# The first two weight tiles behind each norm run on chunks without rstd

### Which function is being tuned?

```python
def adaln(x, w, shift, scale):      # rmsnorm, then scale and shift from the modulation
    return rmsnorm(x, w) * (1 + scale) + shift
def hybrid_layer(xs, cs, c, c_ctx, ...):
    sh1x, sc1x, g1x, sh2x, sc2x, g2x = modulation(c, w_mod, b_mod)
    ux = adaln(xs, norm1_w, sh1x, sc1x) @ w_in        # the same for the context, cs
    pool_x = pool_mixer(ux[..., :o_ssd], ...)         # moving mean minus the value
    # state-space mixer, attention over context and latents
    mix_x = jnp.concatenate([pool_x, ssd_x, attn_x], axis=-1) @ w_out
    xs = xs + g1x * mix_x
    xs = xs + g2x * swiglu(adaln(xs, norm2_w, sh2x, sc2x), w1, w3, w2)
```

### Which lines change?

The chunks are scaled by the gain alone and split as soon as the residual is complete, and the first two tiles behind each norm run on them, one after the other, with the matmuls of the norm's sum and spread between their chunks (the modulation's at the first norm). Their results are multiplied by rstd as they leave PSUM; behind the second norms the shift goes through the matmul as two more columns and is added afterwards, and behind the first norms the two tiles feed the pool mixer, where a constant cancels. ScalarE and VectorE normalize the chunks meanwhile, in place, and the third and fourth tile run on them, the fourth three chunks behind the third. The third tile's own weight buffers go. The order of the projection's tiles is changed (one gate tile now third); squares are all summed on GpSimd, at the first norm on TensorE per token block; the modulation's scale comes first and its shift second, and part 4 is made on TensorE among tiles 4 to 7. All token blocks are loaded at the start, ahead of the vector rows. The core of the diff:

```diff
-FEAT_COLS = (0, 128, 512, 640, 768, 896, 256, 384)
+FEAT_COLS = (0, 128, 256, 512, 640, 768, 896, 384)
+Z_TILES = (2, 7)
+XBC0 = 3
...
+        ORDER = (1, 0, 4, 2, 3) + tuple(range(5, DEPTH * N_MOD))
+        turn_of = {q: k for k, q in enumerate(ORDER)}
+        ON_PE = 3
...
+        steps_before = {n: [(4, 2 * (n - 4)), (4, 2 * (n - 4) + 1)] for n in range(4, 8)}
...
+            def scaled_hi(n, j, sp_):
+                for a, b in sp_:
+                    ins = act.activation(h_hi[:, j, a:b], x_res[:, j, a:b], ACT.Copy,
+                                         scale=gain[n // 2][:, n % 2, 0 if a == CTX else 1, j:j + 1])
+                ins.then_inc(xp_hi_ready, 1)
...
+            def first_gate(l, sp_):
+                act.wait_ge(pair_free[0], pair_use(up_base[l][0]) + 1)
+                for a, b in sp_:
+                    g = 0 if a == CTX else 1
+                    ins = act.activation(silu_a[:, a:b], silu_a[:, a:b], ACT.Silu, bias=shift_out[:, 0, g:g + 1])
+                ins.then_inc(first_silu, 1)
...
-            for t in range(2):
+            for t in range(TT):
                 load_tokens(t)
...
+            def norm(l, which, sp_, first):
+                n = 2 * l + which
...
+                def chunk(j):
                     act.wait_ge(t_ready, n * INCS["t_ready"] + j + 1)
                     for a, b in sp_:
                         g = 0 if a == CTX else 1
                         m = own.mark(act.activation(nrm[:, j % 2, a:b], nrm[:, j % 2, a:b], ACT.Identity,
                                                     bias=mods[l][:, 3 * which, g, j:j + 1], scale=gain[l][:, which, g, j:j + 1]))
                     act.wait_ge(s_act, m)
+                    if j < KC - 1:
+                        act.wait_ge(xp_used, n * INCS["xp_used"] + j + 1)
+                    else:
+                        act.wait_ge(tile_done, first + 2)
                     act.activation(h_hi[:, j, r0:T], nrm[:, j % 2, r0:T], ACT.Copy).then_inc(h_hi_ready, 1)
-                split_third_hi(next_tile + 2, which)
+                if n:
+                    split_hi(first + 1)
+                    mean_root(n, r0)
+                act.wait_ge(rstd_pe, n * INCS["rstd_pe"] + 1)
+                act.activation(rstd_all[:, r0:T].rearrange("p (b n) -> p b n", b=2), rstd_view(r0), ACT.Copy).then_inc(rstd_out, 1)
+                split_hi(first + 2)
+                if n == 0:
+                    mod_rows_out(ORDER[1])
+                    act.wait_ge(mods_ready, 2 * 2)
+                chunk(0)
+                if which:
+                    first_gate(l, sp_)
+                chunk(1)
+                chunk(2)
+                split_hi(first + 3)
+                for j in range(3, KC):
+                    chunk(j)
...
+            def scaled_lo(n, j, sp_):
+                dve.wait_ge(xp_hi_ready, n * INCS["xp_hi_ready"] + j + 1)
+                for a, b in sp_:
+                    ins = dve.scalar_tensor_tensor(h_lo[:, j, a:b], x_res[:, j, a:b], gain[n // 2][:, n % 2, 0 if a == CTX else 1, j:j + 1],
+                                                   as_f32(h_hi[:, j, a:b]), ALU.mult, ALU.subtract)
+                ins.then_inc(xp_lo_ready, 1)
...
+            def pool_in(l, ft, N):
+                dve.wait_ge(tile_done, N + 1)
+                for a, b in spans(l):
+                    to = PC0 if a < CTX else PL0
+                    ins = dve.tensor_tensor(pool_u[:, ft, to:to + b - a], bank_of(ft, a, b, l < DEPTH - 1), rstd_all[:, a:b], ALU.mult)
+                ins.then_inc(pair_free[ft], 1)
+            def times_rstd(l, p, dst, N):
+                r0 = lat0(l)
+                dve.wait_ge(tile_done, N + 1)
+                dve.tensor_copy(shift_out[:, p, :], half_banks(l, p, T, T + 2))
+                return dve.tensor_tensor(dst, half_banks(l, p, r0, T), rstd_all[:, r0:T], ALU.mult)
+            def first_product(l, sp_):
+                dve.wait_ge(first_silu, l + 1)
+                for a, b in sp_:
+                    g = 0 if a == CTX else 1
+                    ins = dve.scalar_tensor_tensor(g_f[:, 0, a:b], g_f[:, 0, a:b], shift_out[:, 1, g:g + 1], silu_a[:, a:b], ALU.add, ALU.mult)
+                ins.then_inc(pair_free[1], 1)
+            def norm(l, which, sp_, first):
                 n = 2 * l + which
                 r0 = sp_[0][0]
-                if n:
-                    split_lo(next_tile + 1)
-                    root_inverse(n, r0)
-                dve.wait_ge(rstd_pe, n * INCS["rstd_pe"] + 1)
...
                 def low(j):
                     dve.wait_ge(h_hi_ready, n * INCS["h_hi_ready"] + j + 1)
                     dve.tensor_tensor(h_lo[:, j, r0:T], nrm[:, j % 2, r0:T], as_f32(h_hi[:, j, r0:T]), ALU.subtract)\
                         .then_inc(h_lo_ready, 1)
-                for j in range(KC):
+                def times(j):
                     if j >= 2:
-                        low(j - 2)
                         dve.wait_ge(h_lo_ready, n * KC + j - 1)
-                    dve.tensor_tensor(nrm[:, j % 2, r0:T].rearrange("p (b n) -> p b n", b=2),
-                                      x_res[:, j, r0:T].rearrange("p (b n) -> p b n", b=2), rstd_view(r0), ALU.mult).then_inc(t_ready, 1)
-                low(KC - 2)
-                low(KC - 1)
-                split_third_lo(next_tile + 2, which)
+                    dve.tensor_tensor(nrm[:, j % 2, r0:T], x_res[:, j, r0:T], rstd_all[:, r0:T], ALU.mult).then_inc(t_ready, 1)
+                if n:
+                    split_lo(first + 1)
+                    root_inverse(n, r0)
+                dve.wait_ge(rstd_out, n * INCS["rstd_out"] + 1)
+                times(0)
+                times(1)
+                if which:
+                    times_rstd(l, 0, silu_a[:, r0:T], first).then_inc(pair_free[0], 1)
+                else:
+                    pool_in(l, 0, first)
+                split_lo(first + 2)
+                if n == 0:
+                    mod_bias(0, 0)
+                low(0)
+                times(2)
+                low(1)
+                times(3)
+                if which:
+                    link(times_rstd(l, 1, g_f[:, 0, r0:T], first + 1))
+                else:
+                    pool_in(l, 1, first + 1)
+                low(2)
+                split_lo(first + 3)
+                times(4)
+                low(3)
+                times(5)
+                if which:
+                    first_product(l, sp_)
+                low(4)
+                times(6)
+                low(5)
+                times(7)
+                low(6)
+                low(7)
...
+            def weight_ready(n, i=0):
+                pe.wait_ge(lo_ready, i * 4 + (n + 1))
+                if pair_use(n) > 0 or i > 0:
+                    pe.wait_ge(pair_free[n % 2], i * 2 + pair_use(n))
+            def products(n, k, x_hi, x_lo, sp_, first, last, to):
+                p, w = n % 2, slice(k * P, (k + 1) * P)
+                for q, (ws, xs) in enumerate(((w_hi[p], x_hi), (w_hi[p], x_lo), (w_lo[p], x_hi))):
+                    for a, b in sp_:
+                        ins = pe.matmul(to(p, a, b), ws[:, w], xs(k, a, b), start=(first and q == 0), stop=(last and q == 2))
+                return ins
+            def dense(n, x_hi, x_lo, n_k, sp_, i=0, chunk_ready=None, to=None, after=(), used=None):
+                weight_ready(n, i)
                 for k in range(n_k):
                     if chunk_ready is not None:
                         pe.wait_ge(chunk_ready[0], chunk_ready[1] + k + 1)
-                    w = slice(k * P, (k + 1) * P)
-                    for n, sp_ in zip(tiles, spans_):
-                        p = n % 2
-                        hi, lo = (w_hi[p], w_lo[p]) if third is None else (w3_hi[third], w3_lo[third])
-                        for q, (ws, xs) in enumerate(((hi, x_hi), (hi, x_lo), (lo, x_hi))):
-                            for a, b in sp_:
-                                ins = pe.matmul(bank_of(p, a, b, sp_[0][0] == 0), ws[:, w], xs(k, a, b), start=(k == 0 and q == 0),
-                                                stop=(k == n_k - 1 and q == 2))
-                        if k == n_k - 1:
-                            ins.then_inc(tile_done, 1)
+                    ins = products(n, k, x_hi, x_lo, sp_, k == 0, k == n_k - 1, to or (lambda p, a, b: bank_of(p, a, b, sp_[0][0] == 0)))
+                    if k == n_k - 1:
+                        ins.then_inc(tile_done, 1)
+                    elif used is not None:
+                        ins.then_inc(used, 1)
+                    for at, work in after:
+                        if at == k:
+                            work()
+            LAG = 3
+            def dense_lagged(n, x_hi, x_lo, spans_, chunk_ready):
+                weight_ready(n)
+                for k in range(KC + LAG):
+                    if k == LAG:
+                        weight_ready(n + 1)
+                    for tile, kk, sp_ in ((n, k, spans_[0]), (n + 1, k - LAG, spans_[1])):
```

(77 more changed lines are left out.)

321 lines of the change are left out of this document (171 added, 150 removed).

### What did one profiled run look like?

The page is one execution under the profiler, slowest core; times in us unless marked ns, Lnnn a source line. Parts: engine busy times, 40 slices in busy tenths (PEclk is TensorE's granted clock), DMA queues, the critical chain, the costliest instruction groups (busy, mean ns, idle before and its releaser), DMA issues.

```text
span 1671.9 us, 22011 instructions
## 1 busy us (share of the span) xinstructions
PE 1556.5 (93%) x8966; PEld 1401.3 (84%) x8966; DVE 883.4 (53%) x1148; ACT 569.1 (34%) x849; POOL 154.3 (9%) x156
## 2 busy tenths in 40 slices
PE   4899978899899999999999989997888999999999
PEld 2799857688899999999999978895776888888887
DVE  2586775775754554555544347447574433333333
ACT  3633445532522211222122235254553432222222
POOL 0220144001000000000000023014201000000000
PEclk9899999999899999999999999998999999999999
DMA  8535101033233333333332121320003233333322
GB/s 317 168 110 153 51 1 33 32 93 110 71 119 126 126 125 126 126 126 123 126 104 70 54 78 49 86 76 1 1 26 89 66 98 101 88 99 91 100 78 86
DMA packets 203434, 154.71 MB, mean 93 GB/s; under 512 B 8596, under 2 KB 189660, under 8 KB 203228
## 3 DMA queue, kind: packets, MB, share of 16 engines
q1 hardware_dynamic: 201916, 148.85, 28.8%
q10 hardware_dynamic: 1440, 4.78, 0.8%
HBM read 151.52 MB, written 2.10 MB: 92 GB/s over the span
## 4 chain that ended last, share of the span: by engine, by line
PE 82%; DVE 9%; ACT 4%; issue 2%; DMA 2%; POOL 0%; SPq 0%; ACTq 0%; DVEq 0%
PE banks L1586 68%; PE banks L1662 6%; DVE mod_sum L1130 2%; PE banks L1812 1%; PE banks L1779 1%; DVE neg_max L1399 1%; DMA x_in<-in_x_dram 1%; PE banks L1688 1%; PE banks L1756 1%; ACT nrm L811 1%; DMA mod_ring<-in_w_mod_dram 1%; PE banks L1562 1%; PE banks L1793 1%; PE banks L1525 1%; ACT h_hi L814 1%
## 5 line engine op out<-in xcount | busy, mean ns | idle before, releaser
L1586 PE MATMUL banks<-h_hi,w_hi 128*128 128x384 f32 (+1 forms) x1472 | 443.9, 358 | 24.8 <-DVE h_lo L1165 17.6
L1586 PE MATMUL banks<-h_lo,w_hi 128*128 128x384 f32 (+1 forms) x1472 | 440.7, 356 | 0.0
L1586 PE MATMUL banks<-h_hi,w_lo 128*128 128x384 f32 (+1 forms) x1472 | 440.4, 355 | 0.0
L1102 DVE TENSOR_TENSOR w_lo<-raw,w_hi 128x1056 fp32r<-128x1056 f32 x180 | 237.4, 1319 | 297.9 <-ACT w_hi L771 297.1
L1586 PEld LDWEIGHTS banks<-h_hi,w_hi 128*128 128x128 f32 x1472 | 271.4, 190 | 52.3 <-issue 27.0
L1586 PEld LDWEIGHTS banks<-h_lo,w_hi 128*128 128x128 f32 x1472 | 272.6, 190 | 19.0
L1586 PEld LDWEIGHTS banks<-h_hi,w_lo 128*128 128x128 f32 x1472 | 272.0, 189 | 19.3
L771 ACT ACTIVATE w_hi<-raw 128x1056 fp32r<-128x1056 f32 x180 | 193.9, 1078 | 247.5 <-PE banks L1586 223.7
L1130 DVE SCALAR_TENSOR_TENSOR mod_sum<-mod_ring,cond,mod_sum 128x1024 f32<-128x1024 f32 x140 | 180.1, 1328 | 1.4
L1586 PE MATMUL banks<-g_hi,w_hi 128*128 128x384 f32 (+1 forms) x528 | 159.9, 357 | 0.0
L1586 PE MATMUL banks<-g_hi,w_lo 128*128 128x384 f32 (+1 forms) x528 | 159.3, 356 | 0.0
(11 more groups left out here) (195 smaller groups left out, 1606.6 us busy)
## 6 DMA issues: line engine op xcount, KB each, us to landing
raw<-in_w_dram SPq DMA_DIRECT2D x120, 512.0 KB, 3.8
mod_ring<-in_w_mod_dram SPq DMA_DIRECT2D x96, 512.0 KB, 4.8
raw<-in_w_in_dram SPq DMA_DIRECT2D x32, 512.0 KB, 4.1
raw<-in_w_out_dram SPq DMA_DIRECT2D x16, 512.0 KB, 3.6
raw<-in_w_dram SPq DMA_DIRECT2D x16, 384.0 KB, 3.0
x_in<-in_x_dram ACTq DMA_DIRECT2D x4, 512.0 KB, 15.0
out_dram<-x_out SPq DMA_DIRECT2D x8, 256.0 KB, 2.3
inv_n<-in_count_dram ACTq DMA_DIRECT2D x4, 400.0 KB, 3.0
```

Of the source, the lines that this page charges most:

```text
L1102: dve.tensor_tensor(w_lo[n % 2][:, :], raw[n % 4][:, :], as_f32(w_hi[n % 2][:, :]), ALU.subtract).then_inc(lo_ready, 1)
L1586: ins = pe.matmul(bank_of(p, a, b, sp_[0][0] == 0), ws[:, w], xs(k, a, b), start=(k == 0 and q == 0), stop=(k == n_k - 1 and q == 2))
```

### How long did it take before?

| what | before |
|---|---|
| median time, 3 runs | 1672.77 us (1670.51 to 1678.27) |
| profiled execution | 1673.69 us, span 1671.9 us |
| TensorE busy | 1556.5 us (93%) |
| VectorE busy | 883.4 us (53%) |
| ScalarE busy | 569.1 us (34%) |
| GpSimd busy | 154.3 us (9%) |
| TensorE busy, 0 to 54 us (start and first norm) | 24.00 us, granted clock 0.88 |
| TensorE busy, 414 to 461 us (layer 1, second norm) | 37.62 us, granted clock 0.85 |
| TensorE busy, 991.5 to 1021.5 us (layer 2, first norm) | 19.04 us, granted clock 0.77 |
| TensorE busy, 1285.4 to 1309.5 us (layer 2, second norm) | 16.48 us, granted clock 0.79 |

### What did the forecast say?

TensorE was taken to set the time, 1556.5 of the 1671.9 us span. Gains of 6 + 6 + 4 at three norms and 7 at the start, less 1.5, gave 21.5 us and 1651 us, range 1638 to 1665.

### Faster or slower?

The kernel needs nearly the same time, 0.46% less.

The changed kernel takes 1668.27 us (median of 7 runs, 1664.56 to 1670.13), the kernel before 1678.11 us beside it (7 runs, 1670.51 to 1678.88). The ratio is 0.9954 with an interval of 0.9935 to 0.9973, so the change wins 7.7 us of 1678 (4.5 to 10.9). The forecast was 21.5 us of gain and 1651 us, with a range that ends at 1665. Runs of one kernel lie apart with the mean granted clock: the changed kernel took 1664.56 us at 0.983 and 1670.13 us at 0.977.

What follows compares the result with a forecast made beforehand.

Steps and rivals of the forecast that it cites:

- start, to the end of the fourth tile: At the kernel's start: dense work begins near 36 us instead of 53.8, tiles stretch somewhat, 7 us won.
- part 4 of the modulation on TensorE: Eight modulation steps moved to TensorE were to cost 3.5 us.
- output projection, layer 1: VectorE, relieved of the modulation steps in the output projection, was to give back 2 us.
- layer 1, second norm: TensorE's 13.5 us gap goes except about 3.5; four tiles end near 43 us instead of 49, 6 us won.
- layer 2, first norm: The same head start at the second layer's first norm, likewise 6 us won.
- layer 2, second norm: The same head start at the second layer's last norm, 4 us won.
- dense starts near 36 ... 7 us won: At the start only one modulation is needed first and token loads issue at once; chunks and second modulation stretch tiles.
- what the head start is worth at the later norms: At the last three norms the next tile starts at once on chunks times gain: 6, 6 and 4 us won.
- the last norm: At the second layer's last norm the head start was to win 4 us.
- the product that frees the bank pair: Behind the norm it comes after the sixth multiply, near 30 us, while TensorE wants the fourth tile near 24.
- The way to slower that was named: VectorE's chain holds tiles three and four at every norm, clock falls, token blocks delayed: 1685 us; chance of slower 0.03.

### Why was the prediction wrong?

**The outcome and its main cause.** The change makes the kernel faster, by 7.7 us and not by 21.5. What was to be won at the last three norms came nearly as forecast (12.4 of 16 us). What was to be won at the start turned into a loss: dense work begins 12.0 us sooner (41.78 against 53.81 us), yet the fourth tile ends 1.4 us later (91.5 against 90.1 us) and the token blocks begin 6.1 us later (130.81 against 124.70 us). The cause is work that the change puts into TensorE's own chain there (with one of eight matmuls in its sums of squares, dense work began 6.35 us sooner), and a shift of the modulation that comes last (made earlier, it brought the fourth tile 5.4 us forward). Three edits that touch only this stage (these two, and most of the steps of modulation part 4 cut to 8 columns) together brought the gain over the kernel before to 19.6 us (14.6 to 24.5); the cuts in the sums and in part 4 leave work out that the result needs.

| step of the sum | forecast | measured by the two traces |
|---|---|---|
| start, to the end of the fourth tile | 7 us won | 1.4 us lost |
| part 4 of the modulation on TensorE | 3.5 us lost | 4.7 us lost, fifth tile to token blocks (3.9 are its four pairs of steps) |
| token blocks and mixer, layer 1 | nothing | 2.1 us lost |
| output projection, layer 1 | 2 us won | 1.5 us won |
| layer 1, second norm | 6 us won | 5.7 us won |
| layer 2, first norm | 6 us won | 5.6 us won |
| layer 2, second norm | 4 us won | 1.1 us won at the last down projection (3.1 at the fifth tile) |
| the rest | nothing | 2.1 us lost |

The 2.1 us of the token blocks and the mixer are TensorE's own time: it is busy for 191.2 us of that stretch where it was 187.8, at a granted clock of 0.96 instead of 0.98; what lowered it was not tried.

The measured column adds up to 3.6 us, as the two traced executions lie 3.7 us apart; the medians of seven runs give 7.7 us by their ratio, and which stretch that difference lies in stays open.

**The step that failed: "dense starts near 36 ... 7 us won".** It is 8.4 of the 17.9 us by which the two traces miss the forecast sum. Winning 7 us meant a fourth tile that ends at 83.1 us, 47.1 us behind a start at 36; the start came at 41.8 (5.8 us late), and the tiles took 49.7 us (2.6 us more). The loads ended the wait of before, and I let them end the new one. In the trace of the change the chain from 13 to 35 us is TensorE's: for each of six token blocks about 1.0 us of transposes (1.9 to 2.0 for the first two) and 1.5 us of sums of squares, made there so that the norm needs no pass of its own, with half a microsecond of modulation steps between them. The prediction's sum has nothing for these. With one of the eight matmuls of each sum the first dense matmul came at 35.4 us instead of 41.8, the token blocks began 6.6 us sooner, and the kernel took 1662.05 us, 5.0 less by the ratios. Work that is moved to the engine with spare time is free only while that engine is not the one that others wait for.

**The same step, second half.** I had the second modulation stretch the tiles, and it did: four pairs of steps, 3.9 us, in the first two tiles, which before ran while the engine waited for slabs anyway. What I did not price is their order. The shift's transpose stood behind the seventh chunk of the second tile, no chunk can be normalized before it, and TensorE then waited 5.6 us in the third tile and was granted a clock of 0.86 to 0.89 until the fourth tile's end. With the same work and the shift made within the first tile the waits fell to 3.2 us, the clock behind them stayed at 1.00, the fourth tile ended 5.4 us sooner and the kernel took 1662.35 us, 5.9 less by the ratios. More of this came by the clock (3.2 us of matmul time) than by the waits (2.4 us). That the clock stayed up is not owed to the waits alone: behind the same 3.2 us of waits it fell to 0.84 in the traced run of the kernel with all three edits.

**Right: what the head start is worth at the later norms.** The prediction let TensorE's gap of 13.5 us go, except 3.5 for sum and spread, and let part of the rest come back where the third and fourth tile wait; 5.7 and 5.6 us were left at two norms where it said 6. With the first tiles held until rstd was there, and nothing else changed, the kernel took 1689.34 us, 0.9% more than before the change: the head start carries all of the gain at these norms. In the trace it is worth 19.7 us, and 7.3 of them pay for what the change adds there. One part of that stood in no term of the prediction: the squares are now all added on GpSimd, and without the head start TensorE waits 13.6 us for them at the three norms, where it waited 4.4 us for squares before the change.

**Mis-sized: the last norm.** At the fifth tile behind it 3.1 of the forecast 4 us were there: ScalarE reads that tile's result 38.1 us after the projection's end, and 41.1 us before the change. Two of these 3.1 us were then lost in a stretch without any wait, which is told below. The prediction also left a table load of ScalarE out of the chunk chain: the gate's function is loaded between the first and second chunk. ScalarE's timeline, changed kernel, at the last norm:

```profile
1293.76 1.28 ACT L846 ACT_TABLE_LOAD   x1
1295.05 0.72 ACT L846 ACTIVATE silu_a<-silu_a,shift_out 128x512 f32<-128x512 f32 x1
1295.68 0.80 ACT L858 ACTIVATE nrm<-nrm,mods,gain 128x512 f32<-128x512 f32 x1
```

The second chunk starts 1.9 us after the end of the first, behind the load (1.28 us) and the gate's own function, and TensorE's first wait there is 1.48 us. The Trainium skill (ScalarE: Activation LUTs, What ACT_TABLE_LOAD costs) states 1283 ns for a load, and the trace agrees with 1.28 us; the 2.66 us that it gives for a whole switch are not seen here, where the next activation starts 1.29 us after the load did. What this load costs the kernel was not tried.

**Right in kind, not in size: the product that frees the bank pair.** The prediction had it hold the fourth tile, and it did, for 3.68 and 2.84 us. It is not the cause by itself: with the product moved ahead of a weight split and two multiplies, the waits fell by 0.9 and 1.4 us and ended with a normalized chunk instead.

**The way to slower that was named** (third and fourth tile held at every norm, the clock down in the new wait, token blocks late) came true in kind, most of all at the first norm, and ate part of the gain without outweighing it.

### What carries over to other kernels?

When an engine stops waiting for something, list what else it will do in that time and add up that list before naming the new start: a wait that held useful work is not a gap. When the work of a stage is made earlier, follow the last of its inputs (here a shift of eight small steps) and put that first, for the whole chain waits for the last one. And a head start should be measured by holding it back with all else kept: here that showed 19.7 us under a net of 12.4, and with them a wait for squares that the head start had hidden.

### What did the runs show that was not expected?

The dense tiles that read the normalized chunks run a little slower after the change, with no waits and at a granted clock of 1.00 in both kernels. In layer 2's hidden tiles two tiles take 11.17 us where they took 11.05 (over five such pairs ScalarE's reads of them go from 1320.79 to 1376.65, before from 1326.40 to 1381.63), while the down projections in between keep their pace. The groups by tile of the two kernels, 1325 to 1450 us, the kernel before and then the changed one (ns, minimum, median and maximum):

```profile
L1586 PE MATMUL banks<-h_hi,w_hi x117: 389/390/404, 1324.8 to 1449.5; 128*128 128x512 f32 x117
```

```profile
L1720 PE MATMUL banks<-h_hi,w_hi x116: 391/397/399, 1324.8 to 1449.5; 128*128 128x512 f32 x116
```

Over the seventeen such steps of that stretch it is 2.1 us (17 x 0.126), about what is lost between the fifth tile and the last down projection (2.0). The chunks' rows are eight elements longer since the change, for the two columns of the shift; whether that is the cause was not tried.

And equal waits did not bring equal clocks. Behind waits of 1.48 and 1.69 us, 3 us apart, the next eight pairs of matmuls took 0.84 to 0.98 us each (0.64 from start to start behind the first, against 0.35, so the lower of the clock's two levels, 1.2 and 2.4 GHz) in the kernel with all three edits, where the engine had run at a granted clock of 0.89 before; behind waits of 1.48 and 1.68 us in the kernel with the early shift alone, where it had been 0.93, they took 0.51 to 0.62 us.
